# When VectorE multiplies the attention weights of a unit in a hybrid decoder block: behind the next unit's scans, or behind its own

**Profile.** How to read it: one execution, slowest core, us unless ns; L and a number is a source line. 1 busy time by engine, 2 the same in 40 slices (tenths; PEclk the granted TensorE clock), 3 DMA queues, 4 the chain that set the end, 5 groups by cost and what they waited for, 6 DMA issues and landing times.

```text
span 1890.6 us, 31412 instructions; the slowest of 8 cores (1855.4 to 1890.6 us)
## 1 busy us (share of the span) xinstructions
PE 1502.0 (79%) x9926; PEld 677.2 (36%) x10056; DVE 1175.6 (62%) x1500; ACT 1001.3 (53%) x1541; POOL 231.6 (12%) x331
## 2 busy tenths in 40 slices
PE   3888787988888984434554489999699999999998
PEld 2434333333343441111131144444244444444443
DVE  3599799998999977878999923322333232242212
ACT  5777576766767767868867612121344253152211
POOL 3102011011010021123310001110111000000000
PEclk9999999989999985556755589999799999999999
DMA  8787979989859699576797432451587353443231
GB/s 181 105 131 121 112 107 124 129 114 120 119 96 138 108 161 160 118 159 154 142 203 113 94 68 23 44 84 35 196 226 206 122 190 112 157 162 117 100 112 45
DMA packets 425744, 236.79 MB, mean 125 GB/s; under 512 B 375520, under 2 KB 400224, under 8 KB 417904
## 3 DMA queue, kind: packets, MB, share of 16 engines
q0 software_dynamic: 121840, 134.76, 35.3%
q1 hardware_dynamic: 303744, 100.02, 29.4%
HBM read 179.53 MB, written 34.60 MB: 113 GB/s over the span
## 4 chain that ended last, share of the span: by engine, by line
PE 47%; DVE 23%; issue 11%; DMA 8%; ACT 6%; SPq 3%; DVEq 1%; POOL 0%; ACTq 0%; POOLq 0%
DVE left L895 18%; PE pp L1204 16%; PE pp L1020 12%; PE pp L1216 8%; PE pp L537 4%; DMA attT<-att 3%; DVE att L916 2%; PE pp L517 2%; SPq L946 2%; DMA wsl<-wffin_bf 2%; DMA ls<-yc_d 1%; PE pp L1178 1%; ACT nt L815 1%; ACT tk L818 1%; PE pp L760 1%
## 5 line engine op out<-in xcount | busy, mean ns | idle before, releaser
L895 DVE TENSOR_TENSOR_SCAN left<-nt,left 128x513 bf16<-128x513 f32 x384 | 488.5, 1313 | 4.8 <-ACT nt L815 4.0
L818 ACT ACTIVATE tk<-pp 128x1024 bf16<-128x1024 f32 (+2 forms) x320 | 288.3, 901 | 152.8 <-DVE att L916 151.4
L815 ACT ACTIVATE nt<-pp 128x1024 f32<-128x1024 f32 (+2 forms) x320 | 289.7, 905 | 86.4 <-PE pp L764 44.1
L1204 PE MATMUL pp<-u2T,wsl 128*128 128x512 bf16 x1378 | 309.8, 382 | 15.2 <-DVE hT L1326 7.1
L760 PE MATMUL pp<-kp,qp 64*128 64x512 bf16 (+3 forms) x640 | 134.1, 411 | 134.2 <-ACT tk L818 122.1
L895 DVE TENSOR_TENSOR_SCAN left<-nt 128x129 bf16<-128x129 f32 (+3 forms) x256 | 197.2, 813 | 49.1 <-ACT nt L815 48.5
L1204 PEld LDWEIGHTS pp<-u2T,wsl 128*128 128x128 bf16 x1408 | 137.3, 98 | 182.8 <-issue 23.5
L1326 DVE TENSOR_TENSOR hT<-pp,sl 128x512 bf16<-128x512 f32 x88 | 60.2, 690 | 228.7 <-PE pp L1204 215.4
L916 DVE TENSOR_TENSOR att<-tk,left 128x1024 bf16<-128x1024 bf16 (+2 forms) x320 | 191.4, 598 | 9.7 <-DMA attT<-att 9.3
L1263 ACT ACTIVATE sl<-pp 128x512 f32<-128x512 f32 x88 | 51.9, 597 | 199.0 <-PE pp L1204 194.6
L1216 PE MATMUL pp<-wfo,hT 128*128 128x512 bf16 x690 | 151.8, 379 | 5.3 <-DVE hT L1326 4.6
(11 more groups left out here) (115 smaller groups left out, 1670.3 us busy)
## 6 DMA issues: line engine op xcount, KB each, us to landing
wsl<-wffin_bf POOLq DMA_DIRECT2D x44, 1024.0 KB, 5.8
wsl<-wo_bf POOLq DMA_DIRECT2D x16, 1024.0 KB, 6.2
wffin_bf<-w_ffn_in POOLq DMA_DIRECT2D x22, 512.0 KB, 8.6
xt<-x SPq DMA_DIRECT2D x16, 512.0 KB, 5.9
yc_d<-yst POOLq DMA_DIRECT2D x32, 256.0 KB, 4.0
ls<-yc_d POOLq DMA_DIRECT2D x32, 256.0 KB, 3.6
la<-yc_d POOLq DMA_DIRECT2D x32, 256.0 KB, 5.0
h<-x SPq DMA_DIRECT2D x16, 512.0 KB, 6.6
```

Source lines behind the costliest of these rows:

```text
L815: act.activation(out=nt[k % 3][:, :, 512 - w:512], in_=z[:, :, 512 - w:512], func=AF.Sigmoid, scale=-0.125).then_inc(s_nt, 2)
L818: act.activation(out=tk[k % 3][:, :, 512 - w:512], in_=z[:, :, 512 - w:512], func=AF.Sigmoid, scale=0.125).then_inc(s_tk, 1)
L895: dve.tensor_tensor_scan(out=left[:, par, i, hh, 513 - w:514][:, ::-1], data0=nt[k % 3][:, hh, 512 - w:513][:, ::-1], data1=nt[k % 3][:, h ...
L1204: mm = pe.matmul(bank(2 * r + k), w[:, kc, 256 * k + fi * 128:256 * k + (fi + 1) * 128], u2T[g % 2][:, kc, :], start=kc == 0, stop=kc == K ...
```

**Old kernel.**

| what | us |
|---|---|
| median of the runs before | 1891.12 |
| time of the profiled execution | 1892.09 |
| its span on the slowest core (core 2) | 1890.6 |
| VectorE busy | 1175.6 (62%) |
| TensorE busy | 1502.0 (79%) |
| ScalarE busy | 1001.3 (53%) |
| the two groups of scans of L895, busy | 488.5 and 197.2 |
| multiplications of L916, busy | 191.4 |
| VectorE's share of the chain that ended last | 23% |

**Task.**

```python
N_META, N_HEADS, HEAD_DIM, Q_BLOCK = 16, 16, 64, 128

def stick_breaking_block(q_blk, k_pre, v_pre, q_start):
    z = jnp.einsum("bqhd,bkhd->bhqk", q_blk, k_pre) / math.sqrt(HEAD_DIM)
    mask = s[None, :] < t[:, None]
    sp = jnp.where(mask, jax.nn.softplus(z), 0.0)
    r = lax.cumsum(sp, axis=3, reverse=True)
    a = jnp.exp(jnp.where(mask, z - r, -jnp.inf))
    return jnp.einsum("bhqk,bkhd->bqhd", a, v_pre)

# in the block:
mix = (g_conv * conformer_conv(...) + g_attn * (attention @ w_attn_out)) @ w_o
h = h + rms_norm(mix, post_mix_g)
h = h + rms_norm(ffn(rms_norm(h, pre_ffn_g)), post_ffn_g)
```

**Modification.** In VectorE's loop over the units the multiplication of a unit now follows the two scans of the same unit, ahead of the filling's work, and the extra turn at the end of the loop is gone. The operations, their sizes, their buffers and all semaphores stay the same; every other engine has the program that it had. The core of the diff:

```diff
-            for u in units + [None]:
-                if u is not None:
-                    n, fc, g, ck, i, w = u["n"], u["fc"], u["g"], u["ck"], u["i"], u["w"]
+            for u in units:
+                n, fc, g, ck, i, w = u["n"], u["fc"], u["g"], u["ck"], u["i"], u["w"]
...
                 (waits, then the two scans of unit n, or the meta unit's copies and its scan: as before)
...
-                if u is not None:
-                    for e in (ends_at[0] if u["n"] == 0 else []) + ends_at.get(u["n"] + 1, []):
-                        dve_event(dve, e)
-                    dve_ln(dve, u["n"])
-                if u is None or u["n"] >= 1:
-                    p = units[-1] if u is None else units[u["n"] - 1]
-                    n, fc, g, ck, i, w = p["n"], p["fc"], p["g"], p["ck"], p["i"], p["w"]
-                    m = 4 * fc + g
-                    dve.wait_ge(s_scan, scan_count[n])
-                    dve.wait_ge(s_tk, n + 1)
+                dve.wait_ge(s_scan, scan_count[n])
+                dve.wait_ge(s_tk, n + 1)
...
-                        if k >= 6:
-                            dve.wait_ge(s_att[k % 6], 16 * (k // 6))
-                        dve.tensor_tensor(out=att[k % 6][:, 0:2 * w].rearrange("p (t h k) -> p h t k", h=2, k=128),
-                                          in0=tk[k % 3][:, :, 512 - w:512].rearrange("p h (t k) -> p h t k", k=128),
-                                          in1=left[:, k // 4 % 2, i, :, 514 - w:514].rearrange("p h (t k) -> p h t k", k=128),
-                                          op=ALU.mult).then_inc(s_mul, 1)
+                    if k >= 6:
+                        dve.wait_ge(s_att[k % 6], 16 * (k // 6))
+                    dve.tensor_tensor(out=att[k % 6][:, 0:2 * w].rearrange("p (t h k) -> p h t k", h=2, k=128),
+                                      in0=tk[k % 3][:, :, 512 - w:512].rearrange("p h (t k) -> p h t k", k=128),
+                                      in1=left[:, k // 4 % 2, i, :, 514 - w:514].rearrange("p h (t k) -> p h t k", k=128),
+                                      op=ALU.mult).then_inc(s_mul, 1)
+                for e in (ends_at[0] if u["n"] == 0 else []) + ends_at.get(u["n"] + 1, []):
+                    dve_event(dve, e)
+                dve_ln(dve, u["n"])
```

More of the change, by code:

```diff
@@ new lines, in dve_attention @@
+            for u in units:
+                n, fc, g, ck, i, w = u["n"], u["fc"], u["g"], u["ck"], u["i"], u["w"]
+                m = 4 * fc + g
+                dve.wait_ge(s_nt, 2 * (n + 1))
+                if ck < 0:
+                    par = (n - m - 1) // 4 % 2
+                    dve.wait_ge(s_scan, scan_count[n - 1])
+                    dve.wait_ge(s_cry, 2 * m + 1)
+                    flat = left[:, par, :, :, :].rearrange("p i h c -> p (i h c)")
+                    for hh in range(2):
+                        first = 514 * hh + (385 if g == 0 else 1)
+                        step = 1028 - (128 if g == 0 else 0)
+                        dve.tensor_copy(out=carry[:, hh, :, 16], in_=flat[:, first:first + 3 * step + 1:step]).then_inc(s_cry, 1)
+                    dve.wait_ge(s_cry, 2 * m + 3)
+                    if m >= 1:
+                        dve.wait_ge(s_mul, mul_of_meta(m - 1))
+                    dve.tensor_tensor_scan(out=leftm[:].rearrange("p h i c -> p (h i c)")[:, ::-1],
+                                           data0=ntm[:].rearrange("p h i c -> p (h i c)")[:, ::-1],
+                                           data1=carry[:].rearrange("p h i c -> p (h i c)")[:, ::-1],
+                                           initial=0.0, op0=ALU.mult, op1=ALU.add).then_inc(s_scan, 1)
+                else:
+                    k = n - m
+                    par = k // 4 % 2
+                    if k >= 4:
+                        dve.wait_ge(s_scan, scans_after[k - 4])
+                    if k >= 8:
+                        dve.wait_ge(s_mul, mul_of_unit(k - 8))
+                        if plain[k - 8]["ck"] == 0:
+                            dve.wait_ge(s_cry, 2 * (4 * plain[k - 8]["fc"] + plain[k - 8]["g"]) + 3)
+                    for hh in range(2):
+                        init = 1.0 if ck == g else left[:, 1 - par, i, hh, carry_col(u):carry_col(u) + 1]
+                        dve.tensor_tensor_scan(out=left[:, par, i, hh, 513 - w:514][:, ::-1], data0=nt[k % 3][:, hh, 512 - w:513][:, ::-1],
+                                               data1=nt[k % 3][:, hh, 512 - w:513][:, ::-1], initial=init, op0=ALU.mult,
+                                               op1=ALU.bypass).then_inc(s_scan, 1)
+                dve.wait_ge(s_scan, scan_count[n])
+                dve.wait_ge(s_tk, n + 1)
+                if ck < 0:
+                    if m >= 1:
+                        dve.wait_ge(s_attm, 16 * m)
+                    dve.tensor_tensor(out=attm[:].rearrange("p i h k -> p h i k"), in0=tkm[:], in1=leftm[:, :, :, 1:17], op=ALU.mult).then_inc(s_mul, 1)
+                else:
+                    k = n - m
+                    if k >= 6:
[7 more added lines that the diff above has]
+                dve_ln(dve, u["n"])
```

**Outcome.** The kernel now needs 4.5% more time.

The changed kernel takes 1967.82 us (median of 4 runs, 1964.52 to 1971.33). The kernel before, run beside it on the same chip, takes 1887.58 us as the median of all its four runs, but one of them, 2007.39 us, was in a slower state of the chip, and the other three, with which the ratio is taken, have a median of 1884.04 us. The ratio is 1.0452, 95% interval 1.0386 to 1.0518, so the change costs about 84 us. The execution with a profile took 1971.33 us, with a span of 1969.8 us on its slowest core, core 0. The spans of the eight cores lie between 1952.8 and 1969.8 us.

A forecast was written before the change was run, and what follows sets the result against it. VectorE was taken to bound attention, up to about 1088 us. The sum was 1891 + 80 for the gaps - 25 for recovered idle time = 1946 us; the stated prediction was 1944 us, range 1912 to 1978.

The forecast's parts named there:

- The chain: Attention, up to about 1088 us: VectorE sets the pace; no work moves, but multiplications now wait for just-ended scans.
- The price of a gap: Before each attention multiplication on VectorE: 0.19 to 0.3 us a unit over 352 units, 67 to 106 us, about 80.
- a pair with a single wait between producer and reader: Dependent VectorE operations at 802.32 and 803.09: gap 0.11 us in place of 0.08 overlap, so 0.19 us more.
- The recovery: VectorE's idle time on nt in attention, and gaps filling idle time where ScalarE sets the pace: 25 us back for both.
- The waits for transposes: VectorE's waits in attention, 15.1 and 9.3 us, between multiplications six or more apart: distance, it claimed, stays.
- The rival: Attention: gap costs only 0.19 us, 67 us in all, 50 us idle recovered: 1908 us; within 2% given 0.22.

**Why the prediction was right on the direction and short on the size.**

The main cause: with the change, each multiplication of attention waits for scans that VectorE has only just finished, and VectorE, which sets the pace of attention, stands still for it. (Between 60 and 1088 us of the kernel before it was busy for 920 of 1028 us, TensorE for 730 and ScalarE for 736.) A full unit takes 3.31 us instead of 2.96. Making the multiplication read, and wait for, scans one unit older, in the new order, which gives other attention weights, brought the time back to 1888.4 us (1.002 of before); putting only the fresh wait into the old order made it 1964.1 us (1.043), against 1967.8 us (1.045) of the change.

- **The chain was read rightly.** The prediction said that VectorE bounds attention, and that the change moves no work but takes away the distance between a result and its reader. VectorE's busy time on scans and multiplications rose by 10 us in some 880; its idle time in front of the multiplications rose from 9.7 to 80.6 us. Nothing behind attention changed: that part took 802 us before and 804 after.

- **The price of a gap was sized too low; this is the term that missed.** The prediction took 0.19 to 0.3 us a unit, 0.23 in its sum, or 80 us. It is 0.35 us: 0.24 idle, 0.08 of lost overlap, and 0.02 to 0.03 that the multiplication lasts longer after the gap (0.69 us against 0.66 or 0.67 right behind two scans). Over 352 units this makes up to 123 us. Its lower bound came from a pair with a single wait between producer and reader, whose gap is 0.11 us. Here the wait for the scans is the first of three. Putting it last cut the gap to 0.10 us, the unit to 3.17 us and the time to 1928.0 us. The prediction knew that further waits add, and even called 0.3 its upper estimate, but then summed with a value near the pair's. Its own rows had the step: 0.11 us idle with one wait and 0.17 with two (between the copies of `carry` and the meta scan) make some 0.23 with three, and 0.31 with the lost overlap, so 109 us over 352 units in place of 80.

- **The recovery was sized too low as well, which hid part of the miss.** The prediction gave back 25 us. From up to 123 us to the 87 us by which attention grew on the median core is some 36 us. The traces show where: idle time of VectorE on `nt` fell from about 49 to 22 us and that on transposes from about 12 to 8 us, 31 us together; the waits in front of `ubf` and of the layer norm's steps fell from 12 to 5 us besides. Part of it is the earlier multiplication, worth 22 us in two kernels that differ in nothing else (1942.3 against 1964.1 us). The rest goes with the slower pace: in the old order with the fresh wait, idle time on `nt` fell from 49 to 38 us too.

- **A term was left out.** The filling's work (`ubf`, and the layer norm's `la`) stood between the scans and the multiplication. Had it stayed there, it would have covered the gap in some units: with it put back the gap came 281 times instead of 347, and the kernel took 1942.3 us, 25 us less. This about cancels the 22 us that the earlier multiplication gains, which is why old and new order end at nearly the same time with the fresh wait (1964.1 and 1967.8 us). Without it they end near each other too (1883.7 and 1888.4 us), where no gap is there to be covered. By the traces, some 14 us less idle time on `nt` stand there against 8 us more on transposes and 7 us for the fresh scans of the meta units; no run separates these.

- **The waits for transposes did not quite stay.** The prediction held them to be fixed by the distance between multiplications. In the new order with older scans, at the old pace, VectorE's waits for them were 19 us on the median core instead of 12. It did not matter for the changed kernel, which is slower and waits less for them.

- **The rival.** A gap of only 0.19 us and 50 us of recovered idle time would have given 1908 us. The gap was nearly twice that, so this way was closed at its first term. Another rival is that the displaced filling starves TensorE, whose waits on `ubf` rose from 13 to 66 us. With the old order and the fresh wait they were 22 us, and the kernel took 1964.1 us; with the filling put back they were 48 us, and it took 1942.3 us. The time does not follow them.

The sum with the measured terms: 352 x 0.35 = 123, less 38 of idle time that was taken up, makes 85 us in attention, against 87 on the median core and 84 in the measured time. The forecast fell short of the measured 1967.8 us by 24 us although the price was sized 43 us too low: the recovery was sized some 13 us too low too, and the sum began at 1891 us, where the runs of the kernel before had a median of 1884. Both hid part of the miss, and that is luck.

By the Trainium skill, Perfetto Trace Analysis, section "Per-engine timelines" (the DVE / Act instruction), the profile counts an operation up to its last acknowledged write, the signal becomes visible only after that, and the next operation may begin to fetch before it. The traces agree on both sides: a follower with no fresh wait starts 0.08 us before the recorded end of its predecessor, one with a fresh wait 0.10 us behind it at best. The Trainium skill, VectorE: DVE Perf Modes, section "The DRAIN you can't avoid", reports a chain of copies that took the same time with a semaphore behind each as with one at the end, and says that the semaphore costs nothing extra. Here the measurement differs and decides: letting one wait per unit ask for the scans just issued instead of older ones, with nothing else changed, took the kernel from 1883.7 to 1964.1 us.

**What to carry to other kernels.**

On the engine that sets the pace, a wait for that engine's own latest result has a price even when no other engine is late: here 0.35 us an occurrence, in operations of 0.7 to 2.5 us. Put one independent operation between producer and reader (the next unit's work, or any filling at hand): where `ubf` or a layer norm step stood there, the gap was gone. Where the wait can't be avoided, make it the last one ahead of the instruction: that alone was worth 0.14 us each time, 40 us in all.

**What the runs showed of the hardware that was not expected.**

- Waits that are already met are not free when they stand behind one that isn't. Two of them, for `tk` and for the `att` buffer, added 0.14 us between the end of the scans and the start of the multiplication (0.24 us idle, against 0.10 with the unmet wait put last), and one of them 0.07 us (0.17 us idle in the first units of the changed kernel).
- The same multiplication of 128x1024 elements is recorded with 0.66 or 0.67 us right behind two scans, 0.68 or 0.69 right behind `ubf` or a layer norm step, and 0.69 us after a gap. Over the 320 multiplications of all widths the busy time rose from 191.4 to 196.2 us, though the work is the same, and though the 191.4 hold one odd record of 3.94 us.
